# A down projection by seven block products in place of plain tiles, in a float32 decoder layer on one core

**Profile.** One profiled execution on the slowest core, in us unless ns is written; L12 is line 12 of the kernel. 1 busy time (PEld: TensorE's weight loads), 2 busy tenths in 40 slices (PEclk: granted clock), 3 DMA queues, 4 the chain that ended last, 5 costly groups with the idle time before them and its releaser, 6 DMA issues.

```text
span 2244.7 us, 30780 instructions
## 1 busy us (share of the span) xinstructions
PE 2187.7 (97%) x11040; PEld 1823.9 (81%) x11040; DVE 1119.6 (50%) x1559; ACT 917.5 (41%) x1627; POOL 698.9 (31%) x529
## 2 busy tenths in 40 slices
PE   6999999999999999999999999999999999999998
PEld 4788787887878888888888887888788888878887
DVE  7621423314256656655665544425766666640054
ACT  5544444443345555555555632124433333320013
POOL 6885665666521111111111124321000000043340
PEclk8999999999999999999999999999999999999999
DMA  5112213123231211211211343341222222261221
GB/s 134 49 48 67 86 57 94 58 57 95 81 102 36 66 37 47 65 45 39 75 56 31 129 160 123 89 108 29 85 78 81 84 79 80 75 232 49 72 79 75
DMA packets 251922, 175.66 MB, mean 78 GB/s; under 512 B 41448, under 2 KB 225960, under 8 KB 251840
## 3 DMA queue, kind: packets, MB, share of 16 engines
q1 hardware_dynamic: 221776, 136.46, 20.7%
q10 hardware_dynamic: 30064, 38.10, 5.3%
HBM read 143.36 MB, written 31.18 MB: 78 GB/s over the span
## 4 chain that ended last, share of the span: by engine, by line
PE 85%; DVE 3%; ACT 3%; issue 3%; POOL 2%; DMA 2%; POOLq 1%; ACTq 1%; DVEq 1%; SPq 0%
PE bank L213 19%; PE bank L2273 16%; PE bank L1064 15%; PE bank L2514 10%; PE bank L1277 6%; PE bank L1527 2%; PE bank L1510 2%; PE bank L687 1%; PE bank L2289 1%; DMA raw_first<-in_w_in 1%; PE bank L1517 1%; PE bank L698 1%; PE bank L1564 1%; DVE own_sum_t L486 1%; POOL q_lo_s L941 1%
## 5 line engine op out<-in xcount | busy, mean ns | idle before, releaser
L213 PE MATMUL bank<-u_hi,w_hi 128*128 128x512 f32 x704 | 310.9, 442 | 4.2 <-ACT z_next L1749 3.0
L199 POOL CAST w_hi<-raw 128x1024 fp32r<-128x1024 f32 (+1 forms) x60 | 61.0, 1017 | 711.4 <-PE bank L213 484.7
L213 PE MATMUL bank<-u_hi,w_lo 128*128 128x512 f32 x704 | 277.0, 394 | 0.0
L213 PE MATMUL bank<-u_lo,w_hi 128*128 128x512 f32 x704 | 276.3, 392 | 0.0
L2495 POOL CAST dn_hi<-dn_raw 128x896 fp32r<-128x896 f32 (+1 forms) x24 | 31.2, 1301 | 564.9 <-DMA dn_raw<-in_w_down 460.5
L213 PEld LDWEIGHTS bank<-u_hi,w_lo 128*128 128x128 f32 x704 | 132.4, 188 | 29.0
L201 POOL TENSOR_TENSOR w_lo<-raw,w_hi 128x1024 fp32r<-128x1024 f32 (+1 forms) x60 | 151.2, 2520 | 8.6
L213 PEld LDWEIGHTS bank<-u_hi,w_hi 128*128 128x128 f32 x704 | 133.8, 190 | 20.3 <-ACT z_next L1749 3.4
L213 PEld LDWEIGHTS bank<-u_lo,w_hi 128*128 128x128 f32 x704 | 134.0, 190 | 15.0 <-issue 1.9
L941 POOL TENSOR_TENSOR q_lo_s<-q_sum_s,q_hi_s 128x512 fp32r<-128x512 f32 x92 | 122.1, 1333 | 72.8 <-ACT q_hi_s L996 67.2
L1817 DVE SCALAR_TENSOR_TENSOR conv_out<-conv_in,conv_c,conv_out 128x1024 f32<-128x1024 f32 (+1 forms) x96 | 100.3, 1045 | 15.0 <-issue 12.0
(11 more groups left out here) (433 smaller groups left out, 5864.5 us busy)
## 6 DMA issues: line engine op xcount, KB each, us to landing
raw<-in_w_in SPq DMA_DIRECT2D x36, 512.0 KB, 3.8
raw_first<-in_w_in SPq DMA_DIRECT2D x24, 512.0 KB, 3.7
raw_second<-in_w_in SPq DMA_DIRECT2D x24, 512.0 KB, 4.8
row<-scr_rows ACTq DMA_DIRECT2D x24, 512.0 KB, 4.7
raw_gate<-in_w_gate SPq DMA_DIRECT2D x22, 512.0 KB, 3.8
raw_up<-in_w_up SPq DMA_DIRECT2D x22, 512.0 KB, 3.8
scr_v<-gate_out SPq DMA_DIRECT2D x44, 256.0 KB, 2.1
tmp<-scr_gate ACTq DMA_DIRECT2D x16, 512.0 KB, 3.5
```

Of the source, the lines that this page charges most:

```text
L199: nc.gpsimd.tensor_copy(hi[:, 0:kt, :], raw[slot][:, 0:kt, :])
L213: last = nc.tensor.matmul(bank[dst][:, :], wpart[slot][wp][:, k, :], rhs[ap][:, k, half * HALF:(half + 1) * HALF], start=k == 0 and (wp, a ...
```

**Old kernel.**

| | before |
|---|---|
| median of 3 runs | 2248.0 us |
| profiled execution | 2246.41 us, span 2244.7 us |
| granted TensorE clock, mean | 0.994 |
| PE busy | 2187.7 us, 97% |
| DVE, ACT, POOL busy | 1119.6, 917.5, 698.9 us |
| down projection matmuls (L2514) in the chain that ended last | 10% |

**Computes.**

```python
D_MODEL = 1024
...
D_FF = ((8 * D_MODEL // 3 + 255) // 256) * 256
...
        y_a = y_a @ w_proj_attn[layer]
...
        y_b = o_d.reshape(b, s, D_VAL_B).astype(x.dtype) @ w_proj_delta[layer]

        gate_a, gate_b = jnp.split(jax.nn.sigmoid(gate_raw), N_BRANCHES, axis=-1)
        h = h + (gate_a * y_a + gate_b * y_b) @ w_out[layer]

        hn = rmsnorm(h, norm_ffn[layer])
        h = h + (jax.nn.silu(hn @ w_gate[layer]) * (hn @ w_up[layer])) @ w_down[layer]
    return rmsnorm(h, norm_final)
```

**Patch.** The down projection is cut into three chunks of 6, 8 and 8 tiles of k, and in each chunk into four pairs of output blocks. Pairs 0, 4, 8 and 11 are done by eight plain block products, the other eight by seven, with sums of weight blocks and of v blocks. GpSimd makes the sums and all low parts of the weights and ScalarE their high parts; the plain pairs of chunks 2 and 3 have weight places of their own. Each quarter of v is loaded twice, once as it is and once where a sum is made in place. Each product of a seven-product pair is added to h by VectorE as soon as it ends, or after the next ones that share its bank. Small edits: a load waits one tile later in the attention projection, TensorE waits for the low parts of the delta branch tile by tile, and in the `w_out` product the first block's last k tile comes before the second block.

```diff
-                if f == 3:
+                if f == 4:
...
                         if f == 0 and half == 0:
-                            pe.wait_ge(b_low, NB)
+                            pe.wait_ge(b_low, max(B_PLACE[NSLOT + kk] for kk in range(k + 1)) + 1)
                         last = branch_pe(pe, f % 2, k, NSLOT + k, half, OB[f % 2][half], k == 0, k == NHB - 1)
...
                         product(0, i, half, k, (m_prod, 4 * KT - 3 + 2 * i + half))
-            pe.wait_ge(m_low, KT)
-            for i in range(2):
+                pe.wait_ge(m_low, KT)
                 for half in range(2):
                     product(0, i, half, KT - 1, None)
                     residual(0, i, half)
...
```

More of the change, by code:

```diff
@@ L2377, in up_act @@
                     up_step_act(act, NFF // 2 - 1, b, i, last=b == 1)
-                    if b == 1 and i >= 3:
-                        v_cast(act, i - 3)
+                    if b == 1:
+                        first_chunk_act(act, i)
         def up_vec(dve):
-            for i in range(3, 7):
+            up_add_vec(dve, 0, 1, 4)
+            up_next_vec(dve, 0, 1, 3)
+            up_next_vec(dve, 0, 1, 4)
+            for i in range(5, 7):
                 up_step_vec(dve, 0, 1, i)
@@ L2390, in up_vec @@
                     up_step_vec(dve, NFF // 2 - 1, b, i, last=b == 1)
-                    if b == 1 and i >= 3:
-                        v_low(dve, i - 3)
+                    if b == 1:
+                        first_chunk_vec(dve, i)
         def up_store(sp, it, b):
@@ L2425, in build @@
[L2425 to L2447, removed]
+        KH, V_ROW = (3, 4, 4), (0, 6, 14)
+        NDN = 4 * len(KH)
+        LAST_UP = 7 * (NFF - 1)
+        PLAIN = (("a", "x11", 0, 0), ("c", "x21", 0, 0), ("b", "x11", 1, 0), ("d", "x21", 1, 0),
+                 ("b", "x12", 1, 1), ("a", "x12", 0, 1), ("d", "x22", 1, 1), ("c", "x22", 0, 1))
@@ new lines, in free_after @@
+        def free_after(n, name):
+            place_ = place_of(n, name)
+            for m in range(n - 1, -1, -1):
+                if is_plain(m):
+                    for other in PLAIN_CAST:
+                        if place_of(m, other) == place_:
+                            return m, PLAIN_FREE[other]
+                elif place_ in BEFORE:
+                    return m, BEFORE[place_] + 1
+            return None
+        PARTS_BEFORE = [sum(len(cast_order(m)) for m in range(n)) for n in range(NDN + 1)]
@@ new lines, in build @@
+        SUMS_BEFORE = [4 * sum(not is_plain(m) for m in range(n)) for n in range(NDN + 1)]
+        DONE_BEFORE = [sum(8 if is_plain(m) else 7 for m in range(n)) for n in range(NDN + 1)]
+        ADDED_BEFORE = [sum(4 if is_plain(m) else 7 for m in range(n)) for n in range(NDN + 1)]
+        dn = {x_: sem("dn_" + x_) for x_ in ("done", "added", "sum", "high", "low")}
+        v_summed, v_high_done, v_low_done = ba_split, ba_done, ba_turned
+        V_SUM_BEFORE, V_HIGH_BEFORE, V_LOW_BEFORE = 1, 2, NCH
@@ new lines, in build @@
+        dn_loaded, LOADED_BEFORE = (qp["first"], qp["second"]), 16 * NQ
+        v_loaded = {o: x_load[i] for i, (o, _, _) in enumerate(V_LOADS)}
+        V_BEFORE = {o: 96 if o == "t2" else 32 for o in v_loaded}
+        dn_raw = (raw_gate, raw_up)
+        second_raw = [at(f"second_raw{i}", [P, KT, P], F32, T_AT["t3"] + 4096 * i) for i in range(2)]
+        dn_hi, dn_lo = dict(p_hi), dict(p_lo)
+        for i, place_ in enumerate((OUT_AT, OUT_AT + 4096, OUT_AT + 8192, w0 + 32768)):
+            dn_hi[f"p{i}"] = at(f"dn_hi_p{i}", [P, 4, P], F32R, place_)
+            dn_lo[f"p{i}"] = at(f"dn_lo_p{i}", [P, 4, P], F32R, place_ + 2048)
@@ new lines, in part_sum, with wait_place @@
+        def part_sum(n, name):
+            return p_sum[name][:, 0:KH[n // 4], :]
+        def wait_place(eng, n, name):
+            freed = free_after(n, name)
+            if freed is not None:
+                eng.wait_ge(dn["done"], DONE_BEFORE[freed[0]] + freed[1])
+            elif place_of(n, name) in BEFORE:
+                eng.wait_ge(up["done"], LAST_UP + BEFORE[place_of(n, name)] + 1)
+            else:
+                eng.wait_ge(up["v"], 2 * NFF)
+                for b in range(2):
+                    eng.wait_ge(up_stored[b], 16 * NFF)
@@ L2454, in load_v @@
[L2454 to L2460, removed]
-            else:
[L2462 to L2498, removed]
@@ new lines, in v_low, with v_sum @@
+        def v_low(dve, c, o, again=False):
[3 more added lines that the diff above has]
+                                    ALU.subtract).then_inc(v_low_done, 1)
+        def v_sum(dve, c, o):
+            first, second = {"t1": ("x12", "t1"), "t3": ("t2", "t3"), "t2": ("t2", "t1"), "t4": ("t4", "t2")}[o]
+            for name in {"t1": ("x12", "t1"), "t3": ("t2", "t3"), "t2": (), "t4": ("t4",)}[o]:
+                dve.wait_ge(v_loaded[name], V_BEFORE[name] + 16 * (c + 1))
+            if o in ("t2", "t4"):
+                dve.drain()
+            hs = slice(0, KH[c])
+            nc.vector.tensor_tensor(t_sum[o][:, hs, :], t_sum[first][:, hs, :], t_sum[second][:, hs, :],
+                                    ALU.subtract).then_inc(v_summed, 1)
@@ L2511, in down_pe @@
         def down_pe(pe):
-            def product(n, i, half, g, part, k, k0, end, first):
+            def product(n, dst, name, o, kk, kh, start, stop):
                 for wp, ap in PASSES:
[L2514 to L2518, removed]
@@ L2524, in down_pe @@
+                return last
+            for n in range(NDN - 1):
[3 more added lines that the diff above has]
+                    pe.wait_ge(up["added"], 3 * NFF - 3)
+                elif n == 2:
                     pe.wait_ge(up["v"], 2 * NFF)
                     pe.wait_ge(up["added"], 3 * NFF)
[L2526 to L2538, removed]
-                                if part == 0 and k == 0:
-                                    wait(pe, dn["added"], 4 * (g - 2) + 2 * i + half + 1)
-                                product(n, i, half, g, part, k, k0, (k == kt - 1, part == len(parts) - 1 and k == kt - 1),
-                                        part == 0 and k == 0)
@@ L2544, in down_pe @@
+            n, kh = NDN - 1, KH[2]
+            pe.wait_ge(dn["added"], ADDED_BEFORE[n - 1])
             for half in range(2):
                 for i in range(2):
-                    if half == 0:
-                        pe.wait_ge(dn["split"], 22 + i + 1)
-                    wait(pe, dn["added"], 4 * 5 + 2 * i + half + 1)
-                    for k in range(kt):
-                        product(22, i, half, 7, 0, k, 0, (k == kt - 1, k == kt - 1), k == 0)
+                    for k in range(2 * kh):
+                        name, o = (("a", "c"), ("b", "d"))[i][k // kh], (("x11", "x12"), ("x21", "x22"))[k // kh][half]
+                        if k % kh == 0:
+                            pe.wait_ge(dn["low"], low_at(n, name))
+                            if half == 1:
+                                pe.wait_ge(v_low_done, V_LOW_BEFORE + 8 * 2 + 9)
+                            elif i == 1:
+                                pe.wait_ge(dn["added"], ADDED_BEFORE[n])
+                        last = product(n, bank[TAIL_BANKS[i][half]][:, :], name, o, k % kh, kh, k < kh, k >= kh)
+                        if k == 2 * kh - 1:
+                            last.then_inc(dn["done"], 1)
@@ L2551, in down_pe @@
                         if half == 1:
                             final_step_pe(pe, i, k)
-        def down_add(dve, g):
-            before = 8 * g + 4 if g < 4 else 4 * g + 16
-            for x_, y_ in ((0, 0), (0, 1), (1, 0), (1, 1)):
-                i, half = (y_, x_) if g == 7 else (x_, y_)
-                dve.wait_ge(dn["done"], before + 2 * x_ + y_ + 1)
-                hf = h_t[:, 2 * (g % 4) + i, half * HALF:(half + 1) * HALF]
-                nc.vector.tensor_tensor(hf, hf, bank[DN_BANKS[g % 2][i][half]][:, :], ALU.add).then_inc(dn["added"], 1)
-                if g >= 4:
-                    final_sum_vec(dve, g - 4, i, half, 2 * x_ + y_)
-                if g == 7 and half == 1:
-                    final_step_vec(dve, i)
@@ new lines, in next_chunk_vec, with first_chunk_vec @@
+        def next_chunk_vec(dve, c, m):
[8 more added lines that the diff above has]
+                v_sum(dve, c, "t3")
+        def first_chunk_vec(dve, i):
+            if i == 4:
+                v_low(dve, 0, "x11")
+            elif i == 5:
+                v_low(dve, 0, "x21")
+                v_sum(dve, 0, "t1")
+                v_low(dve, 0, "x12")
+            elif i == 6:
+                v_low(dve, 0, "x22")
+                v_sum(dve, 0, "t3")
@@ new lines, in first_chunk_act @@
+        def first_chunk_act(act, i):
+            if i == 1:
+                part_cast(act, 0, "a")
+            elif i == 2:
+                part_cast(act, 0, "c")
+            elif i == 3:
+                v_cast(act, 0, "x11")
+            elif i == 4:
+                v_cast(act, 0, "x21")
```

(46 more changed lines are left out.)

119 lines of the change are left out of this document (68 added, 51 removed).

**Estimate beforehand.** The prediction took TensorE, 100.00 of 100 us busy in the down projection, as the bound: 2248.0 - 19.7 (fewer matmuls) - 2.4 (b_lo stop) + 3 (stops at chunk changes) gives 2229 us, range 2223 to 2238.

**Effect.** Slower: a run takes 1.5% more time than it did.

The changed kernel takes 2280.9 us (2278.97 to 2283.63, 4 runs) against 2248.5 for the kernel before: ratio 1.0147, 95% interval 1.0135 to 1.0159. It is slower.

The account below looks back on a forecast made before the run.

Parts of the forecast that it names:

- The saving: Down projection: eight seven-product pairs drop 87 of 1,056 matmuls, at 0.226 us each, 19.7 us.
- all added work beside TensorE: Down projection: GpSimd's 14.7 us per 19.0 us pair and VectorE's 36 us per chunk of about 79 fit beside TensorE.
- 3 us of stops at the changes of chunk: Down projection: an estimated 3 us lost in the first chunk, with late t3 and t4 casts, and at other chunk changes.
- GpSimd's price: Seven-product pair of kh 4: four sums and seven low parts at 1.33 us each, 14.7 us against 19.0 of TensorE.
- The loads: Down projection: twenty-five block loads replace eleven tile pairs; at 8.9 us per 512 KB they land ahead of most first uses.
- The order on VectorE: First chunk of the down projection: VectorE's adds stand behind t3 and t4's low parts, within the 3 us for chunk changes.
- The rival that it named: Down projection: GpSimd's chain or VectorE's in-order adds return 24 us over eight pairs, ending at 2250; no separate chance given.
- The 2.4 us on b_lo: Delta branch's projection: a finer wait frees TensorE's one stop on b_lo, 2.4 us; no other small-edit gain counted.

**Why the prediction was wrong.**

It forecast 2229 us, faster, and 2280.9 was measured. The saving was sized right: 87 matmuls fewer at 0.227 us in the full-clock stretches are 19.7 us. The step that failed was the one that put all added work beside TensorE and counted 3 us of stops at the changes of chunk: the runs showed 54.0 us more of waits in the down projection and about 9.2 us lost to the lower clock behind them.

**The main cause.** At the two places where a plain pair is followed by the first seven-product pair of chunks 2 and 3, TensorE stands still for 20.3 and 20.6 us, waiting on VectorE's add, which ends a late chain over DMA, ScalarE, GpSimd and VectorE. With three edits to that chain alone (weights cast ahead of a late block, three quarters of three sums of v left out on VectorE, adds ahead of two low parts) the stops fell to 5.0 and 5.3 us, the time from 2280.9 to 2244.6 us, and the ratio to the kernel before from 1.0147 to 0.9990.

**The account.** In the down projection and final norm, 46.3 us were lost. TensorE's waits in the down projection grew from 1.7 to 55.7 us: 40.9 at those two places, 10.6 in the first seven-product pair of chunk 1, and 4.2 in five stops of under 1.6 us. Matmuls ran at half clock (granted 0.50, the 1.2 GHz level) for about 18.5 us after the four stops of over 4 us, half of which, 9.2 us, is lost; the down projection before had no such stretch. So -19.7 + 54.0 + 9.2 = 43.5; about 3 us are not assigned. Ahead of the down projection 10.3 us were gained.

**GpSimd's price.** The prediction priced a 128x512 operation at 1.33 us, from a stretch of the attention projections, and got 14.7 us for the eleven operations of a pair. At the first of the two long stops these eleven took 24.3 us from begin to end: beside VectorE's subtractions of 128x2048 blocks five of them took 2.81 to 3.33 us, 9.3 us more than at 1.28. When only VectorE's sums were cut to a quarter, three of them fell to 1.54 to 1.74 us and the kernel took 8.5 us less (0.56% by the ratio). The Trainium skill, page "SBUF — State Buffer", section "SBUF: two separate sides", says that GpSimd and a VectorE operation with two SBUF inputs take a shared port pair by an exclusive lock, held for a whole instruction. The trace agrees: GpSimd's sum that begins at 2073.09 us while VectorE is busy ends at 2076.42, 1.14 us after VectorE's operation ends at 2075.28, which is close to its own 1.28; VectorE's operation, which alone takes 2.28 us, had itself begun beside a GpSimd operation and took 3.31. In the pairs where VectorE only adds from PSUM, GpSimd takes 1.29 us.

**The loads.** The prediction said that the blocks still land ahead of most first uses. The DMA engines moved 363 GB/s for 24 us; the block x22 was cast at 2066.5 us, 14 us into the plain pair, and ScalarE held the next pair's weights behind it, in order. Casting two of them first started GpSimd 6.5 us earlier, and the kernel took 9.6 us less (0.65% by the ratio). Moving the loads of those weights ahead of one block in addition gained nothing, as the cast of x22 stayed at 2059.0 us and the sums' casts stood behind it. The Trainium skill, page "DMA: Bandwidth & Descriptors", section "Where 436 GB/s comes from", gives 435 GB/s as the ceiling of the SBUF ports and about 358 GB/s as the limit that binds between HBM and SBUF. These loads come from HBM and moved 363 GB/s over 24 us, and up to 397 in single slices of 0.6 us: below the first figure and above the second, so the measurement decides against the second.

**The order on VectorE.** The prediction saw that the adds stand behind the low parts of t3 and t4, but named it for the first chunk only and priced all stops together at 3 us. With the low parts behind the adds the kernel took 16.4 us less (0.94% by the ratio): the first chunk's stop of 4.3 us vanished and the two long ones lost 5.5 and 5.2 us each.

**The rival that it named** (GpSimd's chain or VectorE's adds stopping TensorE 3 us in each of eight pairs, 2250 us) had the right mechanism, but the wrong place and size: in five of the eight pairs the waits are 0.9 us or less, and the other three are the first of each chunk, where the blocks of v change and their work falls beside the weights'.

**The small edits.** The 2.4 us on b_lo went as forecast; waits of 0.4 and 1.0 us, which the forecast did not count, went too. Put into the kernel before alone, they took its ratio to 0.9958 (0.9941 to 0.9974), more than the 3.8 us of waits, while the traced spans differ by 3.6 us; what the rest is stays open, and a part of it may be the chip, where the kernel before had a median of 2252.0 us against 2246.4 in its traced execution. Two further waits of 2.7 and 2.8 us in the up projection are gone in the changed kernel and stay with the small edits alone; most likely they went with its new order of VectorE's work there. The prediction did not count them.

What was not run: the changed order in the up projection alone, the down projection with the seven products and no late chain at all, and one with each block loaded once; that the down projection without the chain would reach 2229 us is shown by nothing here.

**What to carry to other kernels.**

Fewer matmuls on a saturated TensorE are worth their pitch only while every feeder keeps its deadline, so the feeders must be costed at the place with the most extra work (here the change of v blocks) and not per average pair. Price GpSimd from rows in which VectorE does what it will do beside it. On engines that work in order, look at what stands ahead of the operation that TensorE waits for: three changes of order or length there moved 36 us of 2281.

**What the runs showed of the hardware.**

- GpSimd's 128x512 operations took 1.26 to 1.30 us alone or beside VectorE's adds from PSUM and up to 3.36 us beside VectorE subtractions from SBUF; VectorE's 128x2048 operations went from 2.28 to as much as 3.38 us.
- A stop of 5 us cost about as much clock as one of 20: matmuls started 0.43 us apart, at a granted clock of 0.50, for 3.6 and 5.3 us after two stops of 5 us and for 4.1 and 4.8 us after the two of 20 us, then 0.227 apart again.
- A 1,024 KB load whose neighbours filled the DMA engines took a median of 11.3 us to land, at 363 GB/s in total and up to 397.
